# Seven-product output projection and a later 1/rms scaling in a gated hybrid decoder layer

## The diff under test

Three 1024-column parts of the output projection (columns 0, 1536 and 2560) take 6 of their 16 pairs of k-tiles in seven block products, with sums of merged rows made on VectorE and ScalarE during the last merge; two 512-column parts stay plain. The transposes of merged rows move one chunk later and their split one chunk earlier. The 1/rms scaling of `U` leaves the first recurrence iteration for the second convolution iteration, in eight batches of four k-tiles from slot 5 on (a slot is two chunks); until then every drained result is scaled instead. `NORM_AT` maps slots to batches. The TensorE group 1 of that iteration (chunks 16 to 31) waits, before chunk 16 + c, for batch `KC * c // NORM_TILES`.

```diff
+O_SEVEN = 6
...
+GATES = Plan("NNSNSNSNSNSNSNSN")
+OUTPUT = Plan("NNNSNSNNSNSNSNSN")
+GATE_BLOCKS = GATES.blocks - 1
+OUT_BLOCKS = OUTPUT.blocks - 1
+OUT_PARTS = (("S", 0, 0, 0), ("P", 2, 32, 2), ("S", 3, 48, 3), ("S", 5, 80, 5), ("P", 7, 112, 7))
 AHEAD_UNITS = 2
-NORM_BATCHES = ((0, 8), (8, 16), (16, 24), (24, 28), (28, 32))
+NORM_TILES = 4
+NORM_AT = {5: 0, 6: 1, 8: 2, 9: 3, 10: 4, 11: 5, 12: 6, 13: 7}
...
             def merge(i, first=False, last=False):
                 chunk = MERGE_CHUNK + MERGE * i
-                for u, (_, j) in enumerate(UNITS):
+                for u, (_, j) in enumerate(GATES.units):
                     for h in range(2):
                         load_gates(i, j + KH * h, 2 * u + h, chunk + 2 * u + h)
                     if u == 5 and not first:
@@ -319,30 +344,46 @@
                     for c in range(CB):
                         load_wide(w[0], (i + 1) * OW - OW, c, chunk + 2 * CD + n * CB + c)
                         at_c = n * CB + c
-                        if last and at_c >= 4 and at_c % 2 == 0:
-                            for m in ((0, 1, 2, 3) if at_c == 4 else (at_c // 2 + 1,) if at_c < 12 else ()):
+                        if last:
+                            for m in {3: (0, 1, 2), 9: (3,), 11: (4,), 13: (5,), 15: (6,)}.get(at_c, ()):
                                 if m == 0:
                                     sp.wait_ge(w_used, chunk + 2 * CD)
-                                if m >= 4:
-                                    sp.wait_ge(m_turned, m - 3)
-                                sp.dma_start(MB[m % 4][:, :, :], M_DRAM[m]).then_inc(m_back[m % 4], 16)
+                                if m >= 3:
+                                    sp.wait_ge(m_turned, m - 2)
+                                sp.dma_start(MB[m % 3][:, :, :], M_DRAM[m]).then_inc(m_back[m % 3], 16)
...
+            def load_output(k, col, c, chunk):
+
+                s = c % RING
+                sp.wait_ge(lo_ready, chunk - (RING - 1))
+                src = w_out[0][k * P:(k + 1) * P, col:col + 2 * OW].rearrange("p (g c) -> p g c", c=OW)
+                sp.dma_start(RAW[s][:, :, :], src).then_inc(raw_loaded[s], 16 * KC)
+
+            squared = [4, 6, 10, 14]
+            for p, (kind, n, at_chunk, _) in enumerate(OUT_PARTS):
+                chunk, col = OUT_CHUNK + at_chunk, n * OW
+                width = 2 * OW if kind == "S" else OW
+                for c in range(2 * CD if kind == "S" else CD):
+                    if kind == "S":
+                        load_output(OUTPUT.units[c // 2][1] + KH * (c % 2), col, c, chunk + c)
+                    else:
+                        load_wide(w_out[0], col, c, chunk + c)
+                    if c == (CD if kind == "S" else RING):
+                        if p == 0:
+                            sp.wait_ge(w_used, OUT_CHUNK)
+                            sp.wait_ge(v_ready, 2)
+                        if p >= 2:
+                            sp.wait_ge(h_done, p - 1)
+                            sp.wait_ge(h_sq, squared[p - 2])
+                        x_rows = x[0, :, col:col + width].rearrange("(b p) c -> p b c", p=P)
+                        sp.dma_start(XR[p % 2][:, :, 0:width], x_rows).then_inc(xr_loaded[p % 2], 16)
+                        fw = final_norm_w[col:col + width].partition_broadcast(P)
+                        sp.dma_start(FW[p % 2][:, 0:width], fw).then_inc(xr_loaded[p % 2], 16)
...
             def norm_hi(n):
 
                 act.wait_ge(u_scaled, n + 1)
-                a, b = NORM_BATCHES[n]
-                act.activation(U[:, a:b, 0:T], NT[n % 2][:, 0:b - a, :], ACT.Copy).then_inc(u_norm_hi, 1)
-
-            def seven_hi():
-
-                act.wait_ge(v_sums, 1)
-                act.activation(SV[:, :, :, 0:P], SF32[:, :, :, P:2 * P], ACT.Copy)
-                act.activation(U[:, 0:N_SEVEN, P:T], XT[:, 2, :, :], ACT.Copy).then_inc(v_hi, 1)
-
-            def branch(i, chunk0, a=None, first=False, is_conv=False, last=False):
+                a = NORM_TILES * n
+                act.activation(U[:, a:a + NORM_TILES, 0:T], NT[n % 2][:, :, :], ACT.Copy).then_inc(u_norm_hi, 1)
+
+            def seven_hi(n_th, count, tmp, s1):
+
+                act.wait_ge(v_sums, n_th + 1)
+                act.activation(SV[:, :, 0:count, 0:P], SF32[:, :, 0:count, P:2 * P], ACT.Copy)
+                act.activation(s1, tmp[:, 2, :, :], ACT.Copy).then_inc(v_hi, 1)
+
+            def branch(i, chunk0, a=None, first=False, is_conv=False, norm=False, scaled=False, last=False):
                 for slot in range(SLOTS):
                     for c in (2 * slot, 2 * slot + 1):
                         if not (first and slot < EARLY):
                             hi(chunk0 + BRANCH * i + c + RING, c % RING)
-                    if first and slot in (11, 13, 15):
-                        norm_hi((slot - 11) // 2)
+                    if norm and slot - 1 in NORM_AT:
+                        norm_hi(NORM_AT[slot - 1])
...
+                        for b in range(2):
+                            scale = inv_rms(b) if scaled or norm else 1.0
+                            op = act.activation(CSF[:, b, :], PS[0][:, b, T:2 * T], ACT.Sigmoid, scale=scale)
+                        op.then_inc(gate_c, 1)
...
+                    if last and 6 <= c < 19 and c % 2 == 0:
+                        turned_hi((c - 6) // 2, SC if c < 18 else (PS[0][:, 0, :], PS[0][:, 1, :]))
+                    if last and c == 19:
+                        seven_hi(1, O_SEVEN, YT, OX[:, :, 0:P])
...
+            def rms_diagonal():
+
+                dve.memset(ONES[:, :], 1.0)
                 for b in range(2):
                     op = dve.tensor_scalar(DG[:, b * P:(b + 1) * P], IDN[:, :], inv_rms(b), None, ALU.mult)
                 op.then_inc(rms_ready, 1)
 
             def norm_scale(n):
 
-                a, b = NORM_BATCHES[n]
-                t = NT[n % 2][:, 0:b - a, :]
-                dve.wait_ge(w_used, CD + (b + 1) // KC)
-                after()
-                dve.tensor_tensor(t, U[:, a:b, 0:T], U[:, a:b, T:2 * T], ALU.add)
-                after()
-                dve.tensor_tensor(t, t, RB[:, :].unsqueeze(1).broadcast_to([P, b - a, T]), ALU.mult).then_inc(u_scaled, 1)
+                k = slice(NORM_TILES * n, NORM_TILES * (n + 1))
+                t = NT[n % 2][:, :, :]
+                dve.wait_ge(w_used, CONV_CHUNK + BRANCH + NORM_TILES * (n + 1) // KC)
+                after()
+                dve.tensor_tensor(t, U[:, k, 0:T], U[:, k, T:2 * T], ALU.add)
+                after()
+                dve.tensor_tensor(t, t, RB[:, :].unsqueeze(1).broadcast_to([P, NORM_TILES, T]), ALU.mult).then_inc(u_scaled, 1)
 
             def norm_lo(n):
 
-                a, b = NORM_BATCHES[n]
+                k = slice(NORM_TILES * n, NORM_TILES * (n + 1))
                 dve.wait_ge(u_norm_hi, n + 1)
-                dve.tensor_tensor(U[:, a:b, T:2 * T], NT[n % 2][:, 0:b - a, :], U[:, a:b, 0:T], ALU.subtract).then_inc(u_norm, 1)
-
-            def seven_sums():
+                dve.tensor_tensor(U[:, k, T:2 * T], NT[n % 2][:, :, :], U[:, k, 0:T], ALU.subtract).then_inc(u_norm, 1)
...
-                    if first and slot == 9:
-                        dve.wait_ge(rms_spread, 1)
-                        dve.tensor_copy(RB[:, :], SC[0][:, 0:T])
                     if first and slot == 10:
                         lower_bounds()
-                    if first and slot in (10, 12, 14):
-                        norm_scale((slot - 10) // 2)
-                    if first and slot in (11, 13, 15):
-                        norm_lo((slot - 11) // 2)
-                    if last and slot == 10:
-                        seven_sums()
-                    if last and slot == 12:
-                        seven_lo()
                     if a is not None:
                         attention(a, slot)
+                    if norm and slot == 1:
+                        rms_diagonal()
+                    if norm and slot == 4:
+                        dve.wait_ge(rms_spread, 1)
+                        dve.tensor_copy(RB[:, :], OB[:, 0:T])
+                    if norm and slot in NORM_AT:
+                        norm_scale(NORM_AT[slot])
+                    if norm and slot - 1 in NORM_AT:
+                        norm_lo(NORM_AT[slot - 1])
...
                         if is_conv:
                             dve.wait_ge(gate_c, 2 * i + 1)
-                            dve.tensor_tensor(CF[:, :, :], PS[0][:, :, T:2 * T], CSF[:, :, :], ALU.mult)
-                            after()
-                            dve.tensor_tensor(CF[:, :, :], PS[0][:, :, 0:T], CF[:, :, :], ALU.mult).then_inc(drained, 1)
+                            if unscaled:
+                                dve.tensor_tensor(CF[:, :, :], PS[0][:, :, T:2 * T], CSF[:, :, :], ALU.mult)
+                                after()
+                                op = dve.tensor_tensor(CF[:, :, :], PS[0][:, :, 0:T], CF[:, :, :], ALU.mult)
```

(280 more changed lines are left out.)

211 lines of the change are left out of this document (94 added, 117 removed).

## The program it belongs to

```python
u = rmsnorm(h, norm_w[layer])
proj = jnp.einsum('btd,dc->btc', u, w_in[layer])
(a_q, a_f, a_i, a_g, c_b, c_c, c_h, c_g, g_a, g_b) = jnp.split(proj, split_points, axis=-1)
...
o_a = hgrn2_chunkwise(...)
y_a = rmsnorm(o_a, hgrn_norm_w[layer]) * jax.nn.silu(a_g)
conv = causal_depthwise_conv(c_c * c_h, conv_w[layer])
y_b = (c_b * conv) * jax.nn.silu(c_g)
z_a = jnp.einsum('btc,cd->btd', y_a, w_branch_a[layer])
z_b = jnp.einsum('btc,cd->btd', y_b, w_branch_b[layer])
merged = (jax.nn.sigmoid(g_a + gate_bias[layer, 0]) * z_a
          + jax.nn.sigmoid(g_b + gate_bias[layer, 1]) * z_b)
h = h + jnp.einsum('btd,de->bte', merged, w_out[layer])
return rmsnorm(h, final_norm_w)
```

## The kernel as it stood

| | before |
|---|---|
| median of 3 runs | 2910.14 us (2909.88 to 2911.77) |
| profiled execution | 2909.99 us, span 2908.0 us |
| TensorE (PE) busy | 2862.8 us, 98% of the span |
| VectorE (DVE) busy | 1883.7 us, 65% |
| ScalarE (ACT) busy | 1303.0 us, 45% |
| chain that ended last | PE 95%, DVE 3%, DMA 1%, ACT 1% |
| DMA | 564.06 MB, mean 194 GB/s |

### Profiler output for the unedited kernel

The page is one execution under the profiler, slowest core; times in us unless marked ns, Lnnn a source line. Parts: engine busy times, 40 slices in busy tenths (PEclk is TensorE's granted clock), DMA queues, the critical chain, the costliest instruction groups (busy, mean ns, idle before and its releaser), DMA issues.

```text
span 2908.0 us, 39267 instructions
## 1 busy us (share of the span) xinstructions
PE 2862.8 (98%) x12989; PEld 2370.6 (82%) x12989; DVE 1883.7 (65%) x2056; ACT 1303.0 (45%) x1364; POOL 7.9 (0%) x23
## 2 busy tenths in 40 slices
PE   8899999999999999999999999999999999899998
PEld 7688888888888888888878888888888888688886
DVE  6866666666665545555569687786867768555454
ACT  5443444344434444444445454454545545344443
POOL 1000000000000000000000000000000000000000
PEclk9999999999999999999999999999999999999999
DMA  7455555555555556565556666666666666566665
GB/s 238 149 171 175 173 179 169 176 172 176 173 174 184 190 190 194 189 192 188 188 182 201 210 217 207 204 210 193 217 203 221 199 213 204 206 196 213 218 202 202
DMA packets 428993, 564.06 MB, mean 194 GB/s; under 512 B 25617, under 2 KB 287874, under 8 KB 428930
## 3 DMA queue, kind: packets, MB, share of 16 engines
q1 hardware_dynamic: 428930, 563.25, 60.2%
HBM read 555.28 MB, written 7.86 MB: 194 GB/s over the span
## 4 chain that ended last, share of the span: by engine, by line
PE 95%; DVE 3%; DMA 1%; ACT 1%; issue 0%; DVEq 0%; SPq 0%; ACTq 0%
PE PS L1103 24%; PE PS L1105 23%; PE PS L1104 23%; PE QL L1231 5%; PE QL L1232 5%; PE QL L1233 5%; PE PS L1231 2%; PE PS L1232 2%; PE PS L1233 2%; PE QL L1134 2%; DVE QS L617 1%; PE QL L1111 1%; DVEq L596 0%; ACT QS L387 0%; DMA RP<-in_w_in 0%
## 5 line engine op out<-in xcount | busy, mean ns | idle before, releaser
L617 DVE TENSOR_TENSOR QS<-RP,QS 128x1024 fp32r<-128x1024 f32 x800 | 975.9, 1225 | 886.6 <-ACT QS L387 873.8
L387 ACT ACTIVATE QS<-RP 128x1024 fp32r<-128x1024 f32 x800 | 845.9, 1059 | 1255.8 <-PE PS L1105 1154.2
L1103 PE MATMUL PS<-QS,U 128*128 128x512 f32 x2560 | 1009.5, 394 | 15.7 <-DVE QS L617 15.7
L1105 PE MATMUL PS<-QS,U 128*128 128x512 f32 x2560 | 998.7, 390 | 0.0
L1104 PE MATMUL PS<-QS,U 128*128 128x512 f32 x2560 | 997.8, 390 | 0.0
L1103 PEld LDWEIGHTS PS<-QS,U 128*128 128x128 f32 x2560 | 481.9, 188 | 115.0 <-DVE QS L617 15.2
L1105 PEld LDWEIGHTS PS<-QS,U 128*128 128x128 f32 x2560 | 481.5, 188 | 101.3
L1104 PEld LDWEIGHTS PS<-QS,U 128*128 128x128 f32 x2560 | 482.1, 188 | 97.0
L1231 PE MATMUL QL<-QS,U 128*128 128x512 f32 x688 | 267.9, 389 | 0.0
L1232 PE MATMUL QL<-QS,U 128*128 128x512 f32 x688 | 267.7, 389 | 0.0
L1233 PE MATMUL QL<-QS,U 128*128 128x512 f32 x688 | 267.7, 389 | 0.0
(11 more groups left out here) (215 smaller groups left out, 1873.8 us busy)
## 6 DMA issues: line engine op xcount, KB each, us to landing
RP<-in_w_in SPq DMA_DIRECT2D x1024, 256.0 KB
RP<-in_w_in SPq DMA_DIRECT2D x256, 512.0 KB
RP<-in_w_out SPq DMA_DIRECT2D x128, 512.0 KB
RP<-in_w_branch_a SPq DMA_DIRECT2D x64, 512.0 KB
RP<-in_w_branch_b SPq DMA_DIRECT2D x64, 512.0 KB
XS<-in_x SPq DMA_DIRECT2D x8, 512.0 KB, 5.5
XR<-in_x SPq DMA_DIRECT2D x8, 512.0 KB, 4.6
out_dram<-H SPq DMA_DIRECT2D x8, 512.0 KB, 3.9
```

Of the source, the lines that this page charges most:

```text
L387: act.activation(WS[s][:, :, 0:OW], RAW[s][:, :, :], ACT.Copy).then_inc(hi_ready, 1)
L617: dve.tensor_tensor(WS[s][:, :, OW:2 * OW], RAW[s][:, :, :], WS[s][:, :, 0:OW], ALU.subtract).then_inc(lo_ready, 1)
L1103: pe.matmul(bank, top, w[:, k, 0:OW], start=at_k == 0, stop=False)
L1105: op = pe.matmul(bank, low, w[:, k, 0:OW], start=False, stop=at_k == n_tiles - 1)
```

## On the chip

Change in run time: +1.3%.

| | before | after |
|---|---|---|
| median | 2910.01 us (4 runs) | 2948.47 us (4 runs, 2948.14 to 2948.88) |
| ratio | | 1.0132, 95% interval 1.0114 to 1.015 |
| span of the profiled execution | 2908.0 us | 2947.2 us |
| TensorE instructions | 12,989 | 12,935 |
| VectorE busy | 1883.7 us | 1987.6 us |

The account below looks back on a forecast made before the run. TensorE was taken to bound the kernel. The terms -12.3 - 12.7 - 14 + 38 + 12 + 13 + 4 summed to +28 us, giving 2938 us, range 2914 to 2954, with chance 0.87 of slower.

Parts of the forecast that it names:

- The scaling stalls TensorE in spite of the ring of prepared weights: Second convolution iteration: TensorE waits for remainders of batches 2 to 7 despite three prepared chunks, 35 us; no wait: about 2888 us.
- the diagonal: Convolution with the scaling: TensorE waits for the diagonal of 1/rms, which stands behind its `lo`, 2.8 us.
- The clock falls in these idle times: Convolution with the scaling: the granted clock, 0.82 at the old stall, likely falls again in the idle times, some 12 us.
- The removed stalls: First recurrence iteration: the stall for 1/rms goes, 12.7 us back; merged transposes: stalls mostly vanish, some 14 us.
- The saving of the block products: Output projection: 54 matmuls fewer at the gate stage's pace of 0.227 us each, 12.3 us saved.
- the last merged rows: Last merge: sums, remainder and late `lo` on VectorE delay these rows for TensorE, about 10 us, 3 more by the clock.
- direct reuse of the banks and the start of units: Output projection: reusing banks directly before the third wide part and starting units cost 4 us.

## Review

### Why the kernel became slower, and where the prediction missed

The main cause is the place of the 1/rms scaling in VectorE's program. In the second convolution iteration the kernel took 52.2 us longer, and the stall that the move removed from the first recurrence iteration gave only 14.6 us back. With the scaling put back alone the kernel took 2911.24 us against 2948.47, and with the same scaling work merely begun two slots (four chunks) earlier 2904.57 us. The move itself was therefore sound: with that room it is 6.7 us faster than the scaling in its old place. The prediction's sum was +28 us and the profiled executions lie 39.2 us apart; of the 11 us between them the output projection accounts for 12.5, and the other stages nearly cancel.

- *The scaling stalls TensorE in spite of the ring of prepared weights: right.* The prediction read from the order of the programs that the remainder of batch n stands behind a `lo` which waits for the very chunk before the one that needs batch n, and forecast six waits, 35 us, and 2.8 for the diagonal. The trace has six, 34.7 us, the longest 6.2, and 2.9. The chain after shows the steps with nothing between them: `hi` 1.06, `lo` 1.23, next batch 1.23 and 1.23, remainder 1.15. With the scaling begun one slot earlier the waits on its batches fell to 4.1 us, with two slots to none.
- *The clock falls in these idle times: right, some 12 us forecast.* Of the convolution's 52.2 us, 38.4 are waits (34.7, 2.9 and 0.8), so about 14 are left. The chain of waits shows nearly all of them: behind the six idle times, five of some 6 us and one of 3.6, TensorE ran 5 or 6 matmuls in 2 us at a granted clock of 0.50, 1.2 GHz, before it had 1.00 again. In all 47 matmuls took 0.43 us instead of 0.23, 9.4 us, and the first one after each wait 0.80, 3.4 us more. The Trainium skill, TensorE: Matmul & The Clock Gate, section "What's actually happening", says that the throttled clock is the default and activity releases it. The trace agrees, with a granted clock of 0.50 behind each of these six waits.
- *VectorE's volume as the limit, a rival that the prediction didn't name: mostly not.* With the scaling begun two slots earlier VectorE worked almost without a gap (busy 13.59 of 14 us), 6.02 us for a slot of two chunks against TensorE's 5.45, and cost 2.9 us of waits. The mean load, 65% before and 67% after, shows neither this nor the stalls.
- *The removed stalls: right, a little small.* 14.6 us came back in the first recurrence iteration (12.7 forecast), 15.6 at the merged transposes (14 forecast).
- *The saving of the block products: right in matmuls, not in time.* 54 matmuls at 0.227 us, 12.3 us, are gone, yet the output projection took 17.2 us longer than before, not the 4.7 forecast. For the last merged rows TensorE waited 8.9 us, 10 forecast; what the clock took behind that wait, 3 forecast, wasn't measured apart. The term that was mis-sized is the 4 us for "direct reuse of the banks and the start of units". Measured there are 12.3 us of waits: 3.3 for the drained banks, 5.1 for weights of seven-product units, and 2.0 at the start of each of the two plain parts. The waits account for 8.9 + 12.3 of the 17.2 + 12.3 us that the stage lost and saved; 8.3 us are left, and lost clock is part of them: 0.77 over 7 us behind the bank wait, and again around the last of the 2.0.

```profile
PE PS L1247 <- DVE QS L690: 3.9, 2, 2.0
2803.00:2810.00 7.00, 7.00 (x26) 5.64 (x25) 5.82 (x6) 3.50 (x10) 0.00 (x0) 0.77 0.45 150
2898.00:2905.00 7.00, 5.03 (x16) 3.75 (x15) 4.92 (x5) 4.22 (x6) 0.00 (x0) 0.77 0.45 136
```

The first line has the two waits of the plain parts (from 2500 us on: us in total, times, longest), the others the busy time and matmuls of each engine, with the granted clock third from the right.

Two kinds of these waits the prediction didn't see at all. In the chain of the kernel after, the residual rows and norm gains are issued ahead of a weight load in the same queue, and that load takes 9.62 us to land where those around it take 5.3 to 5.9:

```profile
2597.35 5.30 DMA RP<-in_w_out
...
2611.08 0.38 SPq L384
2611.51 0.47 SPq L386
2612.02 9.62 DMA RP<-in_w_out
2621.72 1.22 DVE QF L1013
```

TensorE then idled 2.7 us between 2620 and 2630. Behind the next two such pairs the load took 8.35 and 7.96 us, and TensorE idled 1.3 and 0.9. And ahead of the plain parts ScalarE squares 1024 columns before the next `hi`. It had stood idle 5.9 us before that, until VectorE had added the residual to the part just finished, so this is the scaling's pattern again, a `hi` behind a step that waits for TensorE's own results:

```profile
2676.74 2.03 ACT XR L617 x7
2678.78 0.95 ACT QS L427
2679.76 1.24 DVE QS L690
```

That the output projection and merged rows come out even is shown by the run with the scaling back (ratio 1.0004, 0.9994 to 1.0013). What each of its waits would give if removed was tried for one alone: with the sums' remainders moved behind the last merged rows, that wait went from 8.9 to 5.3 us. For the transfers, the squares and the drained banks the cause is read from the chain, and no run took them away.

### What to carry to other kernels

A ring of prepared chunks hides nothing of a second product that stands in the same in-order program behind a step the ring releases: count in chunks from the release of the step ahead of it to the chunk that needs it, and compare with the chain between. Here that distance was zero and the iteration took 52 us longer, with four chunks of it the same work cost about 3 us of waits. When stalls of some microseconds recur, add the half clock behind each, here some 13 us on top of 38; and when matmuls are saved, look at every operation that the saving puts ahead of a load, a split or a drain, as here 12.3 us were saved and the stage still took 17.2 us longer, with waits that lead back to VectorE, ScalarE and the load queue.

### What the runs showed of the hardware

The clock answers a short wait differently from run to run. For the diagonal of 1/rms TensorE waited 2.9 us in four kernels with the same program up to there. With the scaling begun one slot earlier the granted clock fell behind it (stretches in us, busy time and instructions of each engine, granted clock, DMA share and GB/s):

```profile
896.00:900.00 4.00, 3.64 (x10) 2.96 (x11) 0.30 (x3) 0.00 (x0) 0.00 (x0) 0.57 0.43 134
```

In the changed kernel it stayed at full, and 19 matmuls ran in the same 4 us instead of 10:

```profile
896.00:900.00 4.00, 4.00 (x19) 3.31 (x19) 0.00 (x0) 0.65 (x1) 0.00 (x0) 1.00 0.44 135
```

With the scaling two slots earlier it stayed at full as well (20 matmuls), and with the last merged rows made first on top of that it fell (12 matmuls, 0.58). That fall is some 2 us, and it hides part of what the shorter wait gained: the profiled executions of these last two kernels are 1.0 us apart (2903.06 and 2902.08), their medians 3.9. Inside the changed kernel, too, one of the two 2.0 us waits ahead of the plain parts was followed by the half clock and the other wasn't. So what a wait of 2 to 3 us costs in clock can't be told from one trace; the waits of 6 us lost the clock each of the five times.
